# Attention's step on TensorE: value products first, the score tile's transposes behind them

## The chip, the cores and the metric

One NeuronCore of a Trainium2 chip runs the whole kernel as one launch. The metric is device time in microseconds; three timed runs of the kernel before gave 1988.44, 1989.07 and 1994.43 us, so its median is 1989.07 us. PE is TensorE's matmul stream and PEld its weight loads (both come from one instruction queue), DVE is VectorE, ACT is ScalarE, POOL is GpSimd, SP issues the DMAs.

## The reference, cut to what matters

One encoder layer is applied to a prompt of 1024 rows and a sample of 512 rows, each with 16 meta tokens in front, all in fp32:

```python
h = rmsnorm(x, norm1_g);  proj = h @ w_in              # q, k, v of groups A and B
oa = neighbourhood_attn(qa, ka, va, rpb_a)             # 8 heads, 2-D window + meta keys
ob = windowed_gqa(qb, kb, vb, t5_table, sink_b)        # 8 heads, band of 3 blocks + meta keys + sink
x = x + concat(rmsnorm(oa), rmsnorm(ob)) @ w_out
x = x + (silu(h2 @ w_gate) * (h2 @ w_up)) @ w_down     # h2 = rmsnorm(x, norm2_g)
```

For a tile of 128 queries of one head both groups come to the same work: logits against up to three blocks of 128 keys and the meta keys, a bias, exp, the product with the values, and a division by the sum of the exponentials.

## The kernel before, in words

The phases follow each other: norm and projection of the two prompt segments, attention of the prompt (about 308 to 503 us of the trace), norm and projection of the sample, attention of the sample (about 643 to 753 us), output projection, feed-forward. Every fp32 product is made of three fp32r products (high x high, high x low, low x high), so operands are split into a high and a low half, and for the probabilities ACT makes the high half and DVE the low one.

Attention walks over tiles n: 16 heads of 8 tiles in the prompt (n = 0 to 127), 16 heads of 4 tiles in the sample (n = 128 to 191). Two tiles are a duo, four tiles are a group (GROUP = 4). All engines run the same loop over n in program order and meet at semaphores. In step n TensorE does, in this order:

- `scores(n + 1)` (L2063 to L2066): four matmuls into bank (n + 1) % 2;
- the value products of the duo of tiles n - 4 and n - 3, or n - 5 and n - 4 in odd steps (`values`, L2092). Two have 256 columns, for a key block that both tiles use: the high half of the probabilities (`pth`) against 128 value columns, the low half (`ptl`) against 64. Where the duo has a further block on this side, two more with 128 columns follow. An even step waits for `p_lo`: the low half of tile n - 3;
- the transposes of tile m = n - 1 (`turn`, L2070), one for each of its two or three key blocks, into bank 2 + m % 2. They wait for `expd` (the exponentials of tile m) and for `p_lo` of tile m - 2, which frees the bank. The last one raises `p_turned`;
- where m % 4 = 1, ahead of these, `turn_meta` (L2075): the transpose of the group's 64 meta columns (`pmeta`), into a free corner of bank 3; once in two heads `turn_sums` (L2080);
- every fourth step `meta_products` (L2103): eight products of meta probabilities and meta values.

The other engines' part of step n:

- ACT: `exponent(n)` (L1275, after DVE's maximum of tile n), then in steps with n % 4 = 2 `raise_meta` (L1292, `pmhl`), then `raise_p(n - 1)` (L1284, `pth`, out of the bank of transposes), in steps with n % 4 = 3 `copy_out` (L1299). `raise_meta` waits for `p_turned` of n, that is for the last transpose of tile n - 1, though it reads only the meta corner of the bank.
- DVE: `highest(n)` (L1661), in steps with n % 4 = 3 `lower_meta` (L1683, `pmhl`, waits for `p_hi` of tile n - 2), then `lower_p(n - 2)` (L1668, `ptl`), the groups' output adds (L1725), and in the sample `keep_meta` (L1676, `pmeta`; in the prompt POOL does it, L1068).

The order on each engine is written out by hand in these loops; no planner moves anything. In the old order the first value product comes, then `turn_meta`, `turn_sums` and the first transpose, the second value product, the second and third transpose, and then the two further value products.

Of the kernel before, what the change touches and what calls it, by code (L numbers as in the profile page):

```python
# [46 lines left out]
GROUP = 4  # L47
# [13 lines left out]
def blocks_of_tile(t, nt):  # L61
    return range(base_of_tile(t, nt), min(t + 1, nt - 1) + 1)


def hybrid_encoder_layer(nc, x_prompt, x_sample, meta_tokens, t5_table, norm1_g, w_in, qn_a_g, kn_a_g,
# [175 lines left out]
    with ExitStack() as ctx:  # L241
        bank = [ctx.enter_context(nc.psum_tensor(f"bank{i}", [P, 512], F32)) for i in range(8)]

        def sem(name):
            return ctx.enter_context(nc.semaphore(name))
# [22 lines left out]
        turned = sem("turned")  # L268
# [30 lines left out]
        expd = sem("expd")  # L299
        p_turned = sem("p_turned")  # L300
        p_hi = sem("p_hi")
        p_lo = sem("p_lo")
# [62 lines left out]
        def wait(eng, s, v):  # L365

            if not isinstance(v, int) or v > 0:
                eng.wait_ge(s, v)
# [131 lines left out]
        def where(n):  # L500

            h = n // 8 if n < 128 else 16 + (n - 128) // 4
            return h, n - first_tile(h)
# [128 lines left out]
        def pair_beside(m, seq):  # L632

            for pair in range(HEADS_OF[seq][0] // 2, HEADS_OF[seq][1] // 2):
                if first_tile(2 * pair + 2) + 2 == m:
                    return pair
            return None
# [1325 lines left out]
        def _(pe):  # L1963
# [104 lines left out]
            def turn(n, c):  # L2068

                return pe.transpose(bank[2 + n % 2][:, c * P:(c + 1) * P],  # L2070
                                    logit[:, n % (2 * GROUP), MK + c * P:MK + (c + 1) * P], ident[:, :])

            def turn_meta(g):
                pe.wait_ge(meta_kept, g + 1)
                pe.transpose(bank[3][0:64, WIN:WIN + P], pmeta[:, g % 2, :], ident[:, :]).then_inc(m_turned, 1)  # L2075

            def turn_sums(pair):
                nt = Head(2 * pair).nt
                pe.wait_ge(inv_done, 2 * pair + 2)
                pe.transpose(bank[2][0:2 * nt, WIN:WIN + P], rinv[:, 0:2 * nt], ident[:, :]).then_inc(rt_turned, 1)  # L2080
# [27 lines left out]
            def attention(seq):  # L2108
                n0, n1 = TILES[seq]
                pe.wait_ge(q_zero, 1 if seq == "prompt" else 2)  # L2110
                for n in range(n0 - 1, n1 + 5):
                    if n + 1 < n1:
                        scores(n + 1)
                    m = n - 1
                    chunks = 0
                    if n0 <= m < n1:
                        h, t = where(m)
                        chunks = len(blocks_of_tile(t, Head(h).nt))
                    duo, side = (n - 4) // 2, n % 2
                    summed = n0 // 2 <= duo < n1 // 2  # L2120
                    if summed:
                        h, t = where(2 * duo)
                        if 2 * duo == n0:
                            pe.wait_ge(v_lo, 5 * SEGS[seq][-1] + 5)
                            pe.wait_ge(root_done, 13 * SEGS[seq][-1] + 13)
                        pe.wait_ge(p_lo, 2 * duo + 2)
                        fresh = t % GROUP == 0 and side == 0
                        if fresh:
                            wait(pe, o_out, max(2 * duo // GROUP - 3, n0 // GROUP))
                    pair = pair_beside(m, seq)  # L2130
                    beside = m % GROUP == 1 and n0 <= m - 5 < n1
                    for i in range(3):
                        if summed and i < 2:
                            op = values(duo, t + side, i, fresh and i == 0)
                        if i == 0 and (chunks or beside or pair is not None):
                            wait(pe, p_lo, min(m - 1, n1))
                            if beside:
                                turn_meta((m - 5) // GROUP)
                            if pair is not None:
                                turn_sums(pair)  # L2140
                        if i == 0 and chunks:
                            pe.wait_ge(expd, m + 1)
                        if i < chunks:
                            turned = turn(m, i)
                            if i == chunks - 1:
                                turned.then_inc(p_turned, 1)
                    if summed:
                        b = t - 1 if side == 0 else t + 2
                        if 0 <= b < Head(h).nt:
                            for i in range(2):  # L2150
                                op = values(duo, b, i, False)
                        if side == 1:
                            op.then_inc(pv_done, 1)
                    if n % GROUP == 0 and n0 <= n - 8 < n1:
                        meta_products((n - 8) // GROUP)

            for g in (0, 1):
                norm(g)
                project(g)
            attention("prompt")  # L2160
            norm(2)
            project(2)
            attention("sample")


# [167 lines left out]
```

## Time and profile before

| | |
|---|---|
| timed runs | 1988.44, 1989.07, 1994.43 us, median 1989.07 us |
| span of the profiled execution | 1992.9 us; its own time is not listed apart (of the timed runs only 1994.43 us is above this span) |
| PE busy | 1868.3 us, 94% of the span |
| PEld busy | 1678.4 us, 84% |
| DVE, ACT, POOL busy | 1301.1, 996.6, 951.9 us |
| transposes of attention, L2070 | 512, 114.6 us of records, mean 283 ns |
| value products, L2092 | 640 in four forms, means 226 to 375 ns |

Records of matmuls overlap each other, since the engine is pipelined and their ends are modelled; what a matmul costs is read from the distance of one start to the next, best on the weight loads. Idle time that the profile ascribes to "issue" had no releaser that it could tell: for ACT's `pmhl` it is the wait for the semaphore of the transposes. The chain of waits that ended last covers the time from about 755 us on, so for attention the waits and the timeline have to be read.

### The profile page before, as it was taken

Reading aid. Unit: us, or ns where it says so; the run is one execution under the profiler, and the core shown is the slowest. Engines: PE = TensorE matmul, PEld = TensorE weight load, DVE = VectorE, ACT = ScalarE, POOL = GpSimd, SP = SyncE. Lnnn points to the kernel's source line nnn. Section 1 sums busy time; section 2 is a strip of 40 time slices with the busy share of each in tenths; the row PEclk is TensorE's granted clock in tenths of the full one; section 3 lists DMA queues with packets and bytes.
Section 4 is the critical chain, followed back from the end, with each engine's and each line's share of the span. In section 5 each row is a group of like instructions: output and inputs, shape, how many; then the busy total and the mean of one; then the engine's idle time right before and its main releaser. Section 6 shows DMA issues by size and latency. Waiting matters only on the chain.

```text
span 1992.9 us, 35832 instructions
## 1 busy us (share of the span) xinstructions
PE 1868.3 (94%) x12047; PEld 1678.4 (84%) x12047; DVE 1301.1 (65%) x2349; ACT 996.6 (50%) x2069; POOL 951.9 (48%) x807
## 2 busy tenths in 40 slices
PE   5995998999699997997899999999999999999998
PEld 3795777999577885887899999899999989999997
DVE  2566657888465886548666666776666676666664
ACT  3354346888435784336454443535444363544432
POOL 1331335765234652114464554646465564646553
PEclk9997998999799898998999999999999999999999
DMA  4442622444422445011332323253233325323321
GB/s 118 134 142 77 160 78 74 115 127 135 106 84 83 135 138 207 22 63 43 127 106 84 123 87 105 85 191 106 84 111 100 105 86 190 106 84 109 102 84 64
DMA packets 178796, 213.33 MB, mean 107 GB/s; under 512 B 12980, under 2 KB 157860, under 8 KB 178700
## 3 DMA queue, kind: packets, MB, share of 16 engines
q1 hardware_dynamic: 178700, 212.10, 34.2%
q8 instruction: 54, 0.88, 0.2%
q14 instruction: 42, 0.34, 0.1%
HBM read 195.76 MB, written 25.18 MB: 111 GB/s over the span
## 4 chain that ended last, share of the span: by engine, by line
PE 56%; DVE 5%; ACT 2%; issue 2%; POOL 1%; DMA 0%; ACTq 0%; POOLq 0%; DVEq 0%; SPq 0%
PE bank L384 18%; PE bank L385 18%; PE bank L386 18%; DVE mvl L1826 1%; POOL msl L1061 1%; ACT msh L1349 0%; DVE qm L1725 0%; DVE tsum L1822 0%; ACT logit L1275 0%; ACT qm L1299 0%; DVE pmeta L1676 0%; DVE logit L1661 0%; DVE ptl L1668 0%; PE bank L2092 0%; PE bank L2070 0%
## 5 line engine op out<-in xcount | busy, mean ns | idle before, releaser
L384 PE MATMUL bank<-mvh,sth 128*128 128x256 f32 x1848 | 526.7, 285 | 17.4 <-DVE act_f L1842 5.6
L385 PE MATMUL bank<-mvl,sth 128*128 128x256 f32 x1848 | 525.7, 284 | 0.0
L386 PE MATMUL bank<-mvh,stl 128*128 128x256 f32 x1848 | 525.5, 284 | 0.0
L384 PEld LDWEIGHTS bank<-mvh,sth 128*128 128x128 f32 x1848 | 357.5, 193 | 20.5 <-issue 16.7
L385 PEld LDWEIGHTS bank<-mvl,sth 128*128 128x128 f32 x1848 | 357.5, 193 | 1.2
L386 PEld LDWEIGHTS bank<-mvh,stl 128*128 128x128 f32 x1848 | 357.4, 193 | 0.0
L1131 POOL TENSOR_TENSOR dl<-draw,dh 128x1024 fp32r<-128x1024 f32 x66 | 157.9, 2415 | 369.3 <-ACT dh L1442 369.3
L1864 DVE TENSOR_TENSOR y<-bank,y 128x512 f32<-128x512 f32 x264 | 182.4, 691 | 166.9 <-PE bank L386 166.1
L995 POOL TENSOR_TENSOR wl<-wraw,wh 128x1024 fp32r<-128x1024 f32 x54 | 132.6, 2457 | 277.4 <-ACT wh L1186 277.4
L1125 POOL TENSOR_TENSOR stl<-graw,sth 128x512 fp32r<-128x512 f32 x132 | 177.2, 1343 | 102.4 <-ACT sth L1424 98.2
L384 PE MATMUL bank<-dh,acth 128*128 128x512 f32 x528 | 210.8, 399 | 7.7 <-DVE y L1864 5.3
L385 PE MATMUL bank<-dl,acth 128*128 128x512 f32 x528 | 209.6, 397 | 0.0
L386 PE MATMUL bank<-dh,actl 128*128 128x512 f32 x528 | 209.0, 396 | 0.0
L384 PE MATMUL bank<-hth,wh 128*128 128x512 f32 (+2 forms) x512 | 200.3, 391 | 4.6 <-DVEq L379 3.8
L1458 ACT ACTIVATE acth<-act_f 128x512 fp32r<-128x512 f32 x66 | 38.2, 624 | 325.3 <-PE bank L386 317.3
L386 PE MATMUL bank<-hth,wl 128*128 128x512 f32 (+2 forms) x512 | 187.2, 366 | 0.0
L385 PE MATMUL bank<-htl,wh 128*128 128x512 f32 (+2 forms) x512 | 185.9, 363 | 0.0
L1125 POOL TENSOR_TENSOR stl<-uraw,sth 128x512 fp32r<-128x512 f32 x132 | 169.3, 1307 | 4.9 <-ACT sth L1424 4.9
L1591 DVE RECIPROCAL rt_p<-rt_p 128x512 f32<-128x512 f32 (+2 forms) x30 | 84.4, 2826 | 89.4 <-ACT rt_p L1251 89.4
L1275 ACT ACTIVATE logit<-logit,negm 128x274 f32<-128x274 f32 (+1 forms) x192 | 113.8, 593 | 38.3 <-DVE negm L1661 37.3
L384 PEld LDWEIGHTS bank<-dh,acth 128*128 128x128 f32 x528 | 100.3, 190 | 31.0 <-DVE y L1864 6.3
L384 PEld LDWEIGHTS bank<-hth,wh 128*128 128x128 f32 x512 | 98.2, 192 | 30.2 <-issue 6.3
(239 smaller groups left out, 4251.8 us busy)
## 6 DMA issues: line engine op xcount, KB each, us to landing
graw<-in_w_gate SPq DMA_DIRECT2D x33, 1024.0 KB, 5.4
uraw<-in_w_up SPq DMA_DIRECT2D x33, 1024.0 KB, 5.4
draw<-in_w_down SPq DMA_DIRECT2D x66, 512.0 KB, 4.3
wraw<-in_w_in SPq DMA_DIRECT2D x54, 512.0 KB, 3.9
bias_rows<-table_a SPq DMA_DIRECT2D x36, 192.0 KB, 3.1
out<-y SPq DMA_DIRECT2D x12, 512.0 KB, 3.3
bias<-table_b SPq DMA_DIRECT2D x28, 201.0 KB, 2.6
table_a<-line_a_dram SPq DMA_DIRECT2D x8, 576.0 KB
```

Source lines behind the costliest of these rows:

```text
L384: pe.matmul(out, lhs[0], rhs[0], start=start, stop=False, skip_group_check=True)
L385: pe.matmul(out, lhs[0], rhs[1], start=False, stop=False, skip_group_check=True)
L386: return pe.matmul(out, lhs[1], rhs[0], start=False, stop=stop, skip_group_check=True)
L995: pool.tensor_tensor(wl[slot][:, :, :], wraw[slot][:, :, :], f32(wh[slot][:, :, :]), ALU.subtract).then_inc(w_lo, 1)
L1061: pool.tensor_tensor(msl[slot][:, :, :], mix_tile(i, slot), f32(msh[slot][:, :, :]), ALU.subtract).then_inc(ms_lo, 1)
L1125: pool.tensor_tensor(stl[:, i, :, :], standing(raw, i), f32(sth[:, i, :, :]), ALU.subtract).then_inc(st_lo_pool, 1)
L1131: pool.tensor_tensor(dl[j][:, :], draw[j][:, :], f32(dh[j][:, :]), ALU.subtract).then_inc(down_lo, 1)
L1275: act.activation(x, x, ACT.Exp, bias=negm[:, h % 2, t:t + 1], scale=-1.0, accum_out=lsum[:, h % 2, t:t + 1]).then_inc(expd, 1)
L1458: act.activation(acth[:, j, :], act_f[:, j, :], ACT.Copy).then_inc(act_hi, 1)
L1591: op = dve.reciprocal(rt[slot][:, u0:u0 + w], rt[slot][:, u0:u0 + w])
L1826: dve.tensor_tensor(mvl[:, i, :, :], moving(g, i), f32(mvh[:, i, :, :]), ALU.subtract).then_inc(mv_lo, 1)
L1864: dve.tensor_tensor(yt, DOWN_BANK[half][:, :], yt, ALU.add).then_inc(y_add, 1)
```

## The change

The loop over i = 0, 1, 2 in which value products and transposes alternate is split. First come all value products of the step (two or four), then the wait for `p_lo` with `turn_meta` and `turn_sums`, then the wait for `expd` and the two or three transposes. Waits and instructions are the same in kind and number; only their order in TensorE's queue is another. `meta_products` still comes last.

```diff
-                    for i in range(3):
-                        if summed and i < 2:
+                    if summed:
+                        for i in range(2):
                             op = values(duo, t + side, i, fresh and i == 0)
-                        if i == 0 and (chunks or beside or pair is not None):
-                            wait(pe, p_lo, min(m - 1, n1))
-                            if beside:
-                                turn_meta((m - 5) // GROUP)
-                            if pair is not None:
-                                turn_sums(pair)
-                        if i == 0 and chunks:
-                            pe.wait_ge(expd, m + 1)
-                        if i < chunks:
-                            turned = turn(m, i)
-                            if i == chunks - 1:
-                                turned.then_inc(p_turned, 1)
-                    if summed:
                         b = t - 1 if side == 0 else t + 2
                         if 0 <= b < Head(h).nt:
                             for i in range(2):
                                 op = values(duo, b, i, False)
                         if side == 1:
                             op.then_inc(pv_done, 1)
+                    if chunks or beside or pair is not None:
+                        wait(pe, p_lo, min(m - 1, n1))
+                        if beside:
+                            turn_meta((m - 5) // GROUP)
+                        if pair is not None:
+                            turn_sums(pair)
+                    if chunks:
+                        pe.wait_ge(expd, m + 1)
+                    for i in range(chunks):
+                        turned = turn(m, i)
+                        if i == chunks - 1:
+                            turned.then_inc(p_turned, 1)
```

## Rows read from the trace of the kernel before

**Rows 1.** Busy time by stage: window, length, PE, PEld, DVE, ACT, POOL, clock, DMA:
```profile
345.00:497.00 152.00, 151.78 (x1351) 150.60 (x1350) 129.18 (x403) 135.31 (x398) 100.12 (x179) 1.00 0.45 126
675.00:745.00 70.00, 65.38 (x541) 60.31 (x540) 57.91 (x182) 60.95 (x177) 46.46 (x98) 1.00 0.49 148
```

**Rows 2.** Waits, 345 to 506 us: who waited for whom, total, times, longest:
```profile
ACT pmhl L1292 <- issue: 5.0, 20, 0.4
```

**Rows 3.** Timeline of TensorE's weight loads, step n = 66: start, length, what:
```profile
413.39 0.19 PEld L2092 LDWEIGHTS bank<-pth,vhl 128*128 128x128 f32 x1
413.52 0.11 PEld L2075 LDWEIGHTS bank<-ident,pmeta 128*64 128x64 f32 x1
413.62 0.14 PEld L2070 LDWEIGHTS bank<-ident,logit 128*128 128x128 f32 x1
413.73 0.14 PEld L2092 LDWEIGHTS bank<-ptl,vhl 128*64 128x64 f32 x1
413.84 0.26 PEld L2070 LDWEIGHTS bank<-ident,logit 128*128 128x128 f32 x2
414.06 0.19 PEld L2092 LDWEIGHTS bank<-pth,vhl 128*128 128x128 f32 x1
414.17 0.14 PEld L2092 LDWEIGHTS bank<-ptl,vhl 128*64 128x64 f32 x1
414.24 0.19 PEld L2063 LDWEIGHTS bank<-kall,qs_p0h 128*128 128x128 f32 x1
```

**Rows 4.** Timeline across the engines behind the transposes of that step:
```profile
413.95 0.38 PE L2070 MATMUL bank<-ident,logit 128*128 128x128 f32 x2
...
414.42 0.27 ACT L1292 ACTIVATE pmhl<-bank 64x128 fp32r<-64x128 f32 x1 [0.34 <-issue]
...
414.59 0.47 ACT L1284 ACTIVATE pth<-bank 128x384 fp32r<-128x384 f32 x1
...
415.17 0.28 DVE L1683 TENSOR_TENSOR pmhl<-bank,pmhl 64x128 fp32r<-64x128 f32 x1 [0.77 <-ACT pth L1284]
...
415.48 0.56 DVE L1668 TENSOR_TENSOR ptl<-bank,pth 128x384 fp32r<-128x384 f32 x1
...
416.10 0.39 PE L2092 MATMUL bank<-pth,vhl 128*128 128x256 f32 x1
```

**Rows 5.** Weight loads of value products with no transpose between, prompt's end:
```profile
501.64 0.19 PEld L2092 LDWEIGHTS bank<-pth,vhl 128*128 128x128 f32 x1
501.75 0.14 PEld L2092 LDWEIGHTS bank<-ptl,vhl 128*64 128x64 f32 x1
501.87 0.19 PEld L2092 LDWEIGHTS bank<-pth,vhl 128*128 128x128 f32 x1
501.99 0.14 PEld L2092 LDWEIGHTS bank<-ptl,vhl 128*64 128x64 f32 x1
```

**Rows 6.** Timeline of the following group: late transposes, ACT without idle time:
```profile
417.78 0.36 PE L2092 MATMUL bank<-pth,vhl 128*128 128x256 f32 x1
...
418.05 0.30 PE L2070 MATMUL bank<-ident,logit 128*128 128x128 f32 x1
...
420.20 0.26 ACT L1292 ACTIVATE pmhl<-bank 64x128 fp32r<-64x128 f32 x1
```

**Rows 7.** Timeline of the sample: meta transpose, last transposes, `pmhl`, in two groups:
```profile
698.00 0.38 PE L2070 MATMUL bank<-ident,logit 128*128 128x128 f32 x2
...
698.55 0.25 ACT L1292 ACTIVATE pmhl<-bank 64x128 fp32r<-64x128 f32 x1
...
703.34 0.36 PE L2092 MATMUL bank<-pth,vhl 128*128 128x256 f32 x1
...
703.97 0.27 PE L2075 MATMUL bank<-ident,pmeta 128*64 128x128 f32 x1 [0.27 <-DVE pmeta L1676]
...
704.31 0.38 PE L2070 MATMUL bank<-ident,logit 128*128 128x128 f32 x2
...
704.98 0.25 ACT L1292 ACTIVATE pmhl<-bank 64x128 fp32r<-64x128 f32 x1
```

**Rows 8.** Timeline, step n = 63: last transposes of tile 62 and its `raise_p`:
```profile
409.57 0.38 PE L2070 MATMUL bank<-ident,logit 128*128 128x128 f32 x2
...
409.98 0.49 ACT L1284 ACTIVATE pth<-bank 128x384 fp32r<-128x384 f32 x1
```

## The prediction, made before the changed kernel was run

> **What bounds the kernel now.** The change touches only the two attention stages, so I read these first, in the busy time by stage. In the prompt's steady part [rows 1] the weight loads are busy 150.60 of 152 us and the matmuls 151.78, at clock 1.00; ACT has 135.31 and DVE 129.18. TensorE looks full. In the sample's steady part it has 60.31 us of loads in 70, ACT 60.95 and DVE 57.91: no engine is full, and the time must lie in who waits for whom.
>
> Then the waits. In the prompt TensorE has almost none in the list, but ACT has one that matters: `raise_meta` (writes `pmhl`) waited 20 times with no releaser named, 5.0 us in all [rows 2], once in a group of four tiles. What released it is seen in the timeline of step n = 66 [rows 4]. The last two transposes of tile 65 start at 413.95 and end at 414.33; ACT, idle for 0.34 us, starts `pmhl` at 414.42, 0.09 us behind them, as the code asks (it waits for `p_turned`). From there a chain of single instructions runs to TensorE and back: `pmhl` 414.42, `pth` 414.59, DVE's `pmhl` 415.17 (after 0.77 us idle), `ptl` 415.48 to 416.04, and 0.06 us later, at 416.10, the first value product of step 68, which waits for just this `ptl`. From the end of the transposes to that product it is 416.10 - 414.33 = 1.77 us. I read the same 1.76 to 1.77 us in most other groups. So the prompt is a ring, not a full engine: value product of step n = 4j, TensorE's work up to the last transpose of step 4j + 2, 1.77 us across ACT and DVE, value product of step 4j + 4. TensorE fills the 1.77 us with the rest of step 4j + 2, step 4j + 3 and the scores of step 4j + 4, and this filling is only just short. Where the last transpose of a step 4j + 2 ends sets the period.
>
> **The change part by part.** Nothing is removed or added. What is moved: in a step with four value products the two or three transposes move behind the last two (128-column) products; no DMA and no SP or POOL instruction is moved, and DVE and ACT keep their order.
>
> *TensorE's own stream.* I count on the starts of weight loads. Old, step 66 [rows 3], from 413.39: to the meta transpose 0.13, transpose 0.10, value low 0.11, transposes 0.11 and (half of 0.22) 0.11, value high 0.11, value low 0.11, next scores 0.07: 0.85 us. New: value products in a row stand in the last steps of the prompt, where there is nothing to transpose [rows 5]: 0.11, 0.12, 0.12; behind the last, 64-column load 0.07 as before the scores [rows 3]; meta transpose to transpose 0.06 to 0.10 (its own load is 64 columns wide, and 0.10 is what stands behind a 256-column product); then transpose, transpose, scores 0.11 each: 0.11 + 0.12 + 0.12 + 0.07 + (0.06 to 0.10) + 3 x 0.11 = 0.81 to 0.85 us. Without the meta transpose the same sum gives 0.74 to 0.75 for old and new. So a step gains 0 to 0.04 us; I take 0.01. A gain by this alone could be had only where TensorE is the bound.
>
> *Where the last transpose comes.* Old: its load starts at 413.96, 0.57 us behind that of the first value product. New: 0.11 + 0.12 + 0.12 + 0.07 + (0.06 to 0.10) + 0.22 = 0.70 to 0.74. It is 0.13 to 0.17 us later; the two steps ahead of it in the ring give back 0.01 each. I take 0.12 us net, with 0.10 and 0.15 as ends. All steps of the kind 4j + 2 in the middle of a head have four value products, so this comes in every group of the prompt. In steps with two value products the order changes, but the last transpose doesn't move.
>
> *What it costs in the prompt.* Where ACT waited for the transposes the ring closes over them and the period grows by the whole 0.12: `pmhl`, `pth`, `pmhl`, `ptl` and the value product each start 0.12 later, and nothing in between has slack (ACT and DVE wait at each link). The view gives 20 such groups [rows 2]; I add two more near the edges: 22 x 0.12 = 2.6 us. In about every fourth group ACT is the one that is late: there `pmhl` starts at 420.20 without idle time [rows 6], and the transposes had ended about 0.09 earlier than they had to. In that group the first transpose also stood late, 0.27 us behind the value product against some 0.20 elsewhere, as it waited for the exponentials; the new order fills this wait (0.06) with value products. 0.12 - 0.09 - 0.06 is below zero: I count nothing for these.
>
> *What it costs in the sample.* There the period isn't set through TensorE. In one group the transposes end at 704.69 and `pmhl` starts only at 704.98, without idle time on ACT: 0.29 us of slack [rows 7]. TensorE had waited for `pmeta` of DVE: 703.34 to 703.97 against 0.20 without a wait, so 0.43 us. The new order puts three value products into this wait, and the transposes behind it end earlier. But ACT and DVE hand work to each other there without asking TensorE, so the gain hides nothing. In the other kind of group the slack is 698.55 - 698.38 = 0.17 us against a needed 0.09: 0.12 later costs 0.04, a few times. With the last group, which ends the stage, I take 0.2 us.
>
> Sum: +2.6 + 0.2 = +2.8 us; with the ends of the shift 22 x 0.10 = 2.2 and 22 x 0.15 + 29 x 0.02 + 0.4 = 4.3. The profiled execution would go from a span of 1992.9 to 1995.7 us; only the run of 1994.43 us lies above that span, so some 1.5 us lie around it. Against the median of 1989.07 the same sum gives 1991.9 us.
>
> A rule of the Trainium skill speaks against this reading: "Perfetto Trace Analysis", section "Identifying the Most-Contended Engine", takes the busy share of the weight loads as the measure of how near TensorE is to its limit. Here it is 99% in the prompt [rows 1], and by the rule the stage would be bound by the loads, whose sum the order doesn't change. The trace contradicts it in one point: the records overlap (0.19 us long, 0.11 apart, [rows 3]), so a share of 99% leaves room. What the rule would give is the first rival.
>
> **The rivals.**
>
> *TensorE's stream alone is the bound.* For it: 151.78 of 152 us busy. Against it: the value product of step 68 stands exactly 0.06 us behind `ptl`, not behind the scores. Then each step gains 0.01: 192 steps, -1.9 us, 1987.2 us.
>
> *Waits covered pay.* If the sample's PE wait were on its path, each of some 14 groups would give back TensorE time: from the meta transpose to the next scores the old order needs 0.68 us, the new 0.35: 14 x 0.33 = 4.6; with the 1.9 above -6.5 us, 1982.6 us. For it: TensorE visibly stands 0.43 us in the sample's groups [rows 7]. Against it: ACT's `pmhl` in the same group starts 0.29 us after the transposes and without idle time, so what came earlier would only wait longer.
>
> *A second ring through ACT closes (the slower side).* Place: steps 4j + 3. The transposes of tile 62 end at 409.95 and `raise_p` starts at 409.98 [rows 8]: there is no slack. Every other such step of the prompt has four value products, so its transposes come 0.12 us later too; `raise_p`, `copy_out`, DVE's add, its maximum and the exponentials follow. This decides once the delay eats ACT's idle time ahead of the next `pmhl`, 0.34 us in rows 4 but less elsewhere. If it does so everywhere, each of the prompt's 31 groups pays 0.24 instead of 0.12 and the sample's 15 pay 0.12: 7.4 + 1.8 = +9.2 us, 1998.3 us.
>
> **How the numbers follow.** My forecast (the ring over `p_turned`) has a chance of 0.57, with 1990.5 to 1994 us as its own range; the stream alone 0.17; waits covered 0.08; the second ring, in whole or for the larger part, 0.18. The runs of the kernel before differ by 0.3% among themselves, and 0.3% (6.0 us) is about what a measurement can tell from no change: 1983.1 to 1995.0 is "same". The forecast of +2.8 us is thus no change that could be told with certainty. Faster takes most of the third case and a little of the second: 0.07. Slower takes most of the fourth and the upper edge of the forecast: 0.22. Same 0.71. The range reaches to 1985.5 for the second case and half of the third, and to 1996.5 for a part of the fourth.
>
> **What would show it.** Right: in the prompt's steps 4j + 2 the last transpose starts about 0.12 us later behind the first value product; ACT's wait ahead of `pmhl` is there in at least as many groups and longer; the chain from the end of the transposes to the value product is still 1.77 us; the value product of steps 4j stands longer behind its scores, and a group takes 0.1 us more (about 5.6 to 5.7 us). The sample's period is unchanged, its wait ahead of the meta transpose shorter. Wrong: the time between transposes' end and value product shrinks, so that something else had set it; transposes in a row stand further apart than 0.11 us; or the sample's period moves.

## The result, and the profile after

The changed kernel took 1995.61 us (median of 16 runs, 1988.97 to 2002.79) against 1992.04 us for the kernel before (16 runs, 1988.44 to 1994.62). The ratio is 1.0020, with a 95% interval of 1.0011 to 1.0029: +4.0 us, +2.2 to +5.8. By the bound of the prediction (0.3%) this is no change; the sign is sure, and it is the predicted one. Of the 3.7 us between the forecast of 1991.9 and the median after, 3.0 come from the kernel before, whose median was 1989.07 in three runs and 1992.04 in sixteen. 1995.61 us is above the prediction's own range for the ring (1990.5 to 1994 us); that the whole stated range holds it, up to 1996.5, is luck: that end was there for the second ring, which did not come.

The page's head after the change: span, and busy time of each engine.

```profile
span 1993.8 us, 35832 instructions
...
PE 1866.8 (94%) x12047; PEld 1674.8 (84%) x12047; DVE 1300.7 (65%) x2349; ACT 997.8 (50%) x2069; POOL 952.0 (48%) x807
```

The span grew by only 0.9 us, but that hides what happened. From the first scores of the prompt's attention to the last product of the sample's it was 445.5 us before and is 451.7 after: the prompt's attention went from 195.9 to 200.7 us, the sample's from 111.0 to 111.8, and the sample's projection between them, which the change doesn't touch, from 138.6 to 139.1. What lies ahead of and behind this stretch, also untouched, was shorter by 5.3 us in this execution. A single span can't carry an effect of this size. The stage can. From here on I read stages and groups of four tiles; the medians of many runs speak for the whole.

Busy time by stage after (window, length, PE, PEld, DVE, ACT, POOL, clock, DMA), the answer to [rows 1]:

```profile
345.00:497.00 152.00, 149.44 (x1333) 146.69 (x1331) 126.55 (x399) 134.32 (x393) 97.38 (x176) 1.00 0.44 122
675.00:745.00 70.00, 63.80 (x530) 57.69 (x529) 58.37 (x182) 60.24 (x173) 45.77 (x98) 1.00 0.52 157
```

Every engine does less in the same 152 us: 1331 weight loads in place of 1350, 1.4% fewer. TensorE's loads were busy 99% of the window before and are 96.5% now. Waits after, 345 to 506 us (who waited for whom, total, times, longest), the answer to [rows 2]:

```profile
DVE pmhl L1683 <- ACT pth L1284: 18.2, 28, 1.2
...
PEld bank L2092 <- DVE ptl L1668: 5.3, 19, 1.3
ACT pmhl L1292 <- PE bank L2075: 4.3, 8, 1.3
ACT pmhl L1292 <- issue: 3.3, 14, 0.3
...
PE bank L2092 <- DVE ptl L1668: 2.1, 6, 1.1
```

ACT's wait ahead of `pmhl` is split over two lines now (the releaser is sometimes named): 7.6 us in 22 cases against 6.0 in 21. What is new is TensorE's wait for `ptl` ahead of the value products, 5.3 us in 19 cases; before it was 1.4 us in 2.

TensorE's weight loads in step n = 62, a step 4j + 2 in the new order, the answer to [rows 3]:

```profile
408.72 0.19 PEld L2092 LDWEIGHTS bank<-pth,vhl 128*128 128x128 f32 x1
...
408.83 0.14 PEld L2092 LDWEIGHTS bank<-ptl,vhl 128*64 128x64 f32 x1
...
408.95 0.19 PEld L2092 LDWEIGHTS bank<-pth,vhl 128*128 128x128 f32 x1
...
409.07 0.14 PEld L2092 LDWEIGHTS bank<-ptl,vhl 128*64 128x64 f32 x1
...
409.15 0.11 PEld L2075 LDWEIGHTS bank<-ident,pmeta 128*64 128x64 f32 x1
...
409.19 0.36 PEld L2070 LDWEIGHTS bank<-ident,logit 128*128 128x128 f32 x3
...
409.52 0.19 PEld L2063 LDWEIGHTS bank<-kall,qs_p0h 128*128 128x128 f32 x1
```

Start to start: 0.11, 0.12, 0.12, 0.08, 0.04, then three transposes 0.11 apart, 0.80 us in all against 0.85. And the chain that follows it across the engines, the answer to [rows 4]:

```profile
409.30 0.49 PE L2070 MATMUL bank<-ident,logit 128*128 128x128 f32 x3
...
409.88 0.27 ACT L1292 ACTIVATE pmhl<-bank 64x128 fp32r<-64x128 f32 x1 [0.24 <-issue]
...
410.05 0.47 ACT L1284 ACTIVATE pth<-bank 128x384 fp32r<-128x384 f32 x1
...
410.63 0.28 DVE L1683 TENSOR_TENSOR pmhl<-bank,pmhl 64x128 fp32r<-64x128 f32 x1 [0.65 <-ACT pth L1284]
...
410.94 0.56 DVE L1668 TENSOR_TENSOR ptl<-bank,pth 128x384 fp32r<-128x384 f32 x1
...
411.17 0.26 PE L2066 MATMUL bank<-kmeta,qs_p0l 128*128 128x18 f32 x1
...
411.56 0.39 PE L2092 MATMUL bank<-pth,vhl 128*128 128x256 f32 x1
```

The transposes end at 409.79, `pmhl` starts 0.09 behind, and the value product at 411.56: 1.77 us, as before. But the product now stands 0.39 us behind the last scores, where 0.11 is the distance without a wait. On average over the steps 4j of the prompt this wait grew from 0.07 to 0.24 us.

I then cut every group of the steady prompt (26 groups, from the value product of one step 4j to the next) in two: I, from that product to the start of the last transpose of step 4j + 2, which is TensorE's own work; and J, from there to the next product, which is the chain over ACT and DVE. This table is worked out from the timelines of all kernels run (means of the 26 groups), and most verdicts below rest on it. "Closed" counts the groups whose J is within 0.007 us of 2.036, at which it piles up (0.27 from the start to the end of a transpose, then 1.77):

| kernel | I, us | J, us | period, us | closed | first value product to last transpose, steps 4j + 2 |
|---|---|---|---|---|---|
| before | 3.595 | 2.067 | 5.662 | 16 | 0.649 |
| after | 3.676 | 2.050 | 5.726 | 25 | 0.766 |
| e1, change but for steps 4j + 2 | 3.576 | 2.067 | 5.642 | 17 | 0.650 |
| e2, change in steps 4j + 2 alone | 3.702 | 2.049 | 5.752 | 25 | 0.767 |
| e3, transposes first in steps 4j + 2 | 3.329 | 2.240 | 5.569 | 0 | -0.028 |
| e4, transposes first in all steps | 2.967 | 2.535 | 5.502 | 0 | -0.028 |
| e5, old order, meta columns out of the chain | 3.803 | 1.994 | 5.797 | 1 | 0.652 |
| e6, the change, meta columns out of the chain | 3.980 | 1.807 | 5.787 | 0 | 0.769 |
| e7, transposes first, meta columns out of the chain | 2.991 | 2.742 | 5.732 | 0 | -0.029 |
| e8, change in the sample alone | 3.593 | 2.069 | 5.662 | 15 | 0.649 |
| e9, transposes first but for steps 4j | 3.255 | 2.207 | 5.462 | 0 | -0.028 |
| e10, extra copy outside the chain | 3.595 | 2.139 | 5.735 | 15 | 0.650 |
| e11, the same copy in the chain | 3.582 | 2.392 | 5.974 | 0 | 0.647 |
| e12, extra sum in the chain | 3.582 | 2.432 | 6.014 | 0 | 0.648 |

In the sample, two groups after the change, the answer to [rows 7]:

```profile
700.92 0.28 PE L2075 MATMUL bank<-ident,pmeta 128*64 128x128 f32 x1
701.03 0.49 PE L2070 MATMUL bank<-ident,logit 128*128 128x128 f32 x3
701.62 0.27 ACT L1292 ACTIVATE pmhl<-bank 64x128 fp32r<-64x128 f32 x1
...
707.50 0.27 PE L2075 MATMUL bank<-ident,pmeta 128*64 128x128 f32 x1 [0.48 <-DVE pmeta L1676]
707.61 0.49 PE L2070 MATMUL bank<-ident,logit 128*128 128x128 f32 x3
...
708.51 0.26 ACT L1292 ACTIVATE pmhl<-bank 64x128 fp32r<-64x128 f32 x1
```

Where TensorE waits for `pmeta`, the transposes end 0.41 us ahead of `pmhl` (0.29 before): earlier, and used by nobody. In the other kind of group the slack fell from 0.17 to 0.10 us.

One more figure is used below: what TensorE's queue needs by itself. For each instruction of TensorE I take the distance to the next start, and in its place a low distance of the same instruction between the same neighbours, over eight of the traces; the sum per group is an estimate of the stream without waits. It depends on how low a distance one takes (10th to 50th percentile: 5.35 to 5.60 us for the kernel before), so differences between kernels are used, and each is given with its span over these choices.

### The profile page after: what moved, and what is told of

Read it like the earlier page. It is cut to its first block, busy times and chain, and to the rows that moved or that the text cites. A ratio compares the mean times of both kernels' runs of the same rounds, so it can differ in the third digit from the quotient of the medians.

```text
span 1993.8 us, 35832 instructions
## 1 busy us (share of the span) xinstructions
PE 1866.8 (94%) x12047; PEld 1674.8 (84%) x12047; DVE 1300.7 (65%) x2349; ACT 997.8 (50%) x2069; POOL 952.0 (48%) x807
## 4 chain that ended last, share of the span: by engine, by line
PE 56%; DVE 4%; ACT 2%; issue 2%; POOL 1%; DMA 0%; ACTq 0%; POOLq 0%; DVEq 0%; SPq 0%
PE bank L384 18%; PE bank L385 18%; PE bank L386 18%; DVE mvl L1826 1%; POOL msl L1061 1%; PE bank L2092 0%; ACT msh L1349 0%; DVE tsum L1822 0%; ACT logit L1275 0%; DVE qm L1725 0%; ACT qm L1299 0%; PE bank L2070 0%; DVE logit L1661 0%; PE bank L2063 0%; DVE ptl L1668 0%
```

## The experiments

Medians and ratios are against the kernel before, run on the same chip in the same session: 1991.68 us for e1 to e4, 1991.29 for e5 to e8, 1991.51 for e9 to e11, 1990.62 for e12. "Prompt" is the time from the scores of tile 8 to those of tile 125 in the profiled execution, "sample" from tile 140 to 188; before they are 168.50 and 75.67 us, after 171.42 and 76.64. In all of them the step's body is written with a `kind`, and the kernels differ in that line. `before_turns` holds the waits with `turn_meta` and `turn_sums`:

```python
if kind == "tfirst":                      # transposes ahead of all value products
    before_turns(); [turn_one(i) for i in range(3)]
for i in range(3):
    if summed and i < 2: op = own_values(i)
    if kind == "old":                     # the kernel before
        if i == 0: before_turns()
        turn_one(i)
if summed: op = far_values() or op
if kind == "new":                         # the changed kernel
    before_turns(); [turn_one(i) for i in range(3)]
```

**e1 and e2: which steps pay.** The theory puts the whole loss into one step in four.

```diff
 # e1_undo_4j2
-kind = "new"
+kind = "old" if n % GROUP == 2 else "new"
 # e2_only_4j2
-kind = "old"
+kind = "new" if n % GROUP == 2 else "old"
```

> The new order in all steps but those with n % 4 = 2 (their last transpose is what raise_meta waits for), which have the old order. Ring over p_turned (my theory): the last transpose of these steps is back at its old place, 0.12 us earlier, so the prompt's group period falls back to that of the kernel before, 5.59 to 5.60 us where ACT waits (5.66 to 5.70 in the changed kernel), and the time to 0 to -1 us against the kernel before. Rival, a second ring through raise_p of the steps 4j + 3, whose transposes are still late: the loss stays, +2 to +4 us. Rival, TensorE's stream alone: about -1.4 us, and then the changed kernel could not have been slower.

> The old order in all steps but those with n % 4 = 2, which alone have the new one. Ring over p_turned: nearly the whole loss of the changed kernel comes from these 48 steps: +3 to +4 us against the kernel before, group period in the prompt 5.67 to 5.71 us. Rival, second ring through the steps 4j + 3: 0 to +1 us. Rival, stream alone: -0.5 us.

Measured: e1 1991.83 us, ratio 0.9998 (0.9990 to 1.0007), prompt 168.00. e2 1995.56 us, 1.0024 (1.0015 to 1.0032), prompt 171.06, sample 74.94. e2 lost a little more than expected (+4.8 us for +3 to +4). So the loss goes with steps 4j + 2 alone: with them in the old order nothing is lost, though steps 4j + 3 have their transposes late, and with them alone in the new order all of it is there. Waits of e2 in the prompt, read as those of after:

```profile
DVE pmhl L1683 <- ACT pth L1284: 19.8, 28, 1.3
...
ACT pmhl L1292 <- PE bank L2075: 4.8, 8, 1.3
PEld bank L2092 <- DVE ptl L1668: 4.5, 16, 1.2
ACT pmhl L1292 <- issue: 4.0, 14, 0.3
```

Again 22 waits ahead of `pmhl`. The second ring of the prediction, through steps 4j + 3, is refuted for this kernel: e1 keeps everything that it needs and costs nothing. e1 also shows the small gain of TensorE's stream: I falls from 3.595 to 3.576 us, 0.02 in the two steps of the ring that keep the new order.

**e3 and e4: the same knob turned the other way.** If a later last transpose costs, an earlier one must gain, until something else binds.

```diff
 # e3_early_4j2
-kind = "old"
+kind = "tfirst" if n % GROUP == 2 else "old"
 # e4_early_all
-kind = "old"
+kind = "tfirst"
```

> The old order, but in steps with n % 4 = 2 all transposes come before all value products, the opposite of the change. Ring over p_turned: their last transpose comes 0.2 to 0.25 us earlier than in the kernel before, and the period falls by what ACT was idle ahead of raise_meta, at most 0.16 to 0.4 us, until TensorE's own stream or ACT binds: 20 groups x 0.1 to 0.2 us = -2 to -4 us against the kernel before; the value products of steps 4j then no longer stand behind ptl, but behind the scores. Rival, stream alone: 0 us, the sum of the loads is the same. Rival, second ring: 0 us.

> In every step all transposes come before all value products. Ring over p_turned: as with the steps 4j + 2 alone, -2 to -4 us against the kernel before, since the other steps' transposes are not in the ring. But there first transposes now stand nearer to the exponentials they need (0.2 us behind them in some steps of the kernel before), and where these come late all value products wait behind them: up to +0.1 us in every fourth group of the prompt and +0.2 in the sample's groups, so between -3 and +2 us. Rival, second ring through raise_p of steps 4j + 3: this one gains more than early transposes in steps 4j + 2 alone, -5 us or more.

Measured: e3 1987.59 us, 0.9977 (0.9966 to 0.9987), prompt 166.08, sample 75.08. e4 1985.65 us, 0.9969 (0.9956 to 0.9981), prompt 163.86, sample 75.46. Against the kernel before that is -4.6 us for e3 and -6.2 us for e4. e3's expectation holds for the time, though the last transpose came 0.68 us earlier, not 0.2 to 0.25. e4's missed: -3 to +2 us was expected, and -5 us or more was the mark of the second ring. Work and instructions are the same as before; only the place of the transposes is another. Busy time of e3 in the prompt, columns as above:

```profile
345.00:497.00 152.00, 152.00 (x1373) 150.52 (x1371) 132.77 (x410) 136.83 (x406) 101.09 (x179) 1.00 0.45 127
```

This is the row to set beside [rows 1]: the loads are busy 150.52 us against 150.60, and 1371 of them fit in against 1350. The busy share said "full" in both. The chain in e3, timeline across the engines:

```profile
413.28 0.49 PE L2070 MATMUL bank<-ident,logit 128*128 128x128 f32 x3
...
413.86 0.27 ACT L1292 ACTIVATE pmhl<-bank 64x128 fp32r<-64x128 f32 x1
...
414.60 0.28 DVE L1683 TENSOR_TENSOR pmhl<-bank,pmhl 64x128 fp32r<-64x128 f32 x1 [0.39 <-ACT pth L1284]
...
414.92 0.56 DVE L1668 TENSOR_TENSOR ptl<-bank,pth 128x384 fp32r<-128x384 f32 x1
...
415.75 0.37 PE L2092 MATMUL bank<-pth,vhl 128*128 128x256 f32 x1
```

`ptl` ends at 415.48 and the value product starts at 415.75, 0.27 us later where the closed ring has 0.06: it stands behind its scores, not behind `ptl`. The ring is open (no group closed), and the gain stops at 0.09 us a group although the last transpose is 0.68 earlier: from there on the value product is held by TensorE's own queue. That queue is itself 0.06 us a group shorter than before (by the estimate of the stream, at every percentile), so about a third of the 0.09 is the room that the open ring leaves, and two thirds is a saving of TensorE's own that only the open ring lets through.

Why e4 gained more than e3 is seen in e9 (below), which keeps the old order in steps 4j and has the same speed as e4. From e3 to e9 a group falls from 5.569 to 5.462 us, by 0.107, and by the estimate the stream alone falls by 0.07 to 0.11. Steps 4j + 3 also play a part in the waits: ACT's `raise_p` waited for the transposes 12 times in e3 and once in e9 (prompt, 345 to 506 us):

```profile
ACT pth L1284 <- PE bank L2070: 2.5, 12, 0.3
```
```profile
ACT pth L1284 <- PE bank L2070: 0.3, 1, 0.3
```

But TensorE stands only 0.01 us a group at the value product of steps 4j in e3, so I read most of e4's surplus as TensorE's own spacing and not as a second ring. No run moves the transposes of steps 4j + 3 alone, so the share of the two isn't shown.

**e5, e6 and e7: cut the ring in another place.** `raise_meta` waits for the last transpose only because it must not read its bank while TensorE writes there. Moved to steps 4j + 3, behind a wait that is long met, it leaves the chain, and then the order of the change should cost nothing. The same edit stands in three kernels with `kind` old, new and tfirst.

```diff
 # ACT, raise_meta and where it is called
-act.wait_ge(p_turned, min(GROUP * g + 6, 128 if g < 32 else 192))
+act.wait_ge(p_lo, min(GROUP * g + 6, 128 if g < 32 else 192))
-if n % GROUP == 2 and n0 <= n - 6 < n1: raise_meta((n - 6) // GROUP)
+if n % GROUP == 3 and n0 <= n - 7 < n1: raise_meta((n - 7) // GROUP)
 # DVE: lower_meta behind lower_p(n - 2) in place of ahead of it
 # TensorE, steps 4j, ahead of the transposes (bank 3 must be free)
+pe.wait_ge(m_lo, (n - 8) // GROUP + 1)
```

> The order of the kernel before, but the meta columns leave the ring: ACT raises them a step later (n % 4 = 3, behind the exponentials, when tile n - 2 has its low half), DVE lowers them behind lower_p, and the transposes of steps 4j wait for that. Ring over p_turned: from the end of the last transpose of step 4j + 2 to the value product of 4j + 4 there are then only raise_p and lower_p, 0.04 + 0.47 + 0.10 + 0.56 + 0.06 = 1.23 us in place of 1.77, so this wait of TensorE goes and the period falls until TensorE's stream or ACT binds: -1 to -3 us against the kernel before. Against this, the first transpose of steps 4j may now stand up to 0.2 us for the meta columns. If the ring is not the cause, 0 us.

> The changed order with the meta columns out of the ring in the same way. Ring over p_turned: with 0.54 us of slack the 0.12 us by which the last transpose is late cost nothing, so the change's price, +4 us between the two orders, falls to between -2 and +1 us (this kernel against the one with the old order and the same edit), and this kernel is as fast as or faster than the kernel before. Rival, a second ring through raise_p of the steps 4j + 3: the changed order stays +2 to +4 us behind the old one. Rival, values in a row or transposes in a row cost TensorE more by themselves: the same +2 to +4.

> All transposes before all value products in every step, and the meta columns out of the ring. Both shorten the same ring, so they do not add up: against the kernel with early transposes alone (6 us below the kernel before) -1 to +1 us. If the early transposes in steps 4j, where all work now waits for the meta columns, hold TensorE up by 0.2 to 0.4 us a group, it is slower than that one by up to +4 us in the prompt.

Measured: e5 1998.17 us, 1.0033 (1.0018 to 1.0048), prompt 172.03, sample 77.42. e6 1999.23 us, 1.0038 (1.0024 to 1.0052), prompt 171.84, sample 78.14. e7 1995.60 us, 1.0020 (1.0011 to 1.0030), prompt 170.38, sample 77.42. One half of the expectation held: between e5 and e6, old and new order, the price of the change is gone from the prompt (171.84 against 172.03). The other half, that the cut is cheap, missed: e5, in the old order, lost 6.6 us. The chain in e5 (its lines of TensorE are numbered one higher):

```profile
463.58 0.26 PE L2067 MATMUL bank<-kmeta,qs_p0l 128*128 128x18 f32 x1
463.62 0.25 ACT L1292 ACTIVATE pmhl<-bank 64x128 fp32r<-64x128 f32 x1
...
463.69 0.36 PE L2093 MATMUL bank<-pth,vhl 128*128 128x256 f32 x1
...
463.90 0.28 DVE L1683 TENSOR_TENSOR pmhl<-bank,pmhl 64x128 fp32r<-64x128 f32 x1 [0.84 <-ACT pmhl L1292]
464.21 0.58 DVE L1661 CUSTOM_DVE_ANT_0 logit<-bank,bias 128x402 f32<-128x402 f32 x1
...
464.28 0.30 PE L2071 MATMUL bank<-ident,logit 128*128 128x128 f32 x1 [0.23 <-issue]
```

The value product is now 0.11 us behind its scores: that wait is gone. In its place DVE waits 0.84 us for ACT's late `pmhl`, with the next maximum queued behind it, and TensorE's first transpose, which must wait for DVE's `pmhl` to free the bank, stands 0.59 us behind the value product. One wait was exchanged for two. So e5 and e6 show that the order of the change is free in the prompt once the ring isn't closed over it: I grows by 0.177 us a group and J falls by 0.187. e7 is still 1.65 us shorter than e5 there (without the edit the same order was 4.6 us shorter). All three missed in their level: e5 was expected at -1 to -3 us and lost 6.6, e6 was to be no slower than the kernel before, and e7, expected within 1 us of e4 or up to 4 us behind it, is 10 us behind. As a way to open the ring the edit is worse than before.

**e8: the sample by itself.** The theory gives the sample 0.2 us; the rival of covered waits gives it a gain.

```diff
-kind = "old"
+kind = "new" if seq == "sample" else "old"
```

> The changed order in the sample's attention alone, the old one in the prompt. Ring over p_turned: the sample has slack (0.29 us where 0.09 are needed) in most groups, so +0.2 us as predicted, at most +1 us; the trace of the changed kernel shows the sample's steady part 1.1 us longer. If more than 2 us of the loss came from here, my account of the sample is wrong.

Measured: 1990.69 us, 0.9997 (0.9986 to 1.0007); prompt 168.51, sample 76.16 (75.67 before). No time is gained or lost that can be measured. Kernels with the same order in this stage differ in their traces: after had 76.64, and e10, with one copy a group more than the kernel before, 75.51. I don't explain the 1.0 us of after's trace any further.

**e9: transposes first wherever nothing waits for the value products first.** In steps 4j e4 sets the transposes ahead of the value products; e9 leaves those steps in the old order.

```diff
-kind = "old"
+kind = "old" if n % GROUP == 0 else "tfirst"
```

> All transposes before all value products in every step but those with n % 4 = 0, which keep the old order. In the kernel with early transposes in every step the value products of steps 4j stand some 0.34 us later behind the scores than without a wait, because the transposes are before them; the p_lo wait is the same for both. Ring over p_turned: the ring then closes over the scores of steps 4j and ACT, and where the first value product stands in steps 4j is of no matter: within 1.5 us of the kernel with early transposes everywhere (6 us below the kernel before). If the early transposes of steps 4j are what brought it from -4 (steps 4j + 2 alone) to -6 us, this one gives -4.

Measured: 1984.43 us (1982.63 to 1987.43), 0.9962 (0.9948 to 0.9976), the fastest of all; prompt 164.05, sample 75.66. This version beats both kernels, by 0.38% the one before. The expectation, within 1.5 us of e4, held: it is 0.07% (1.4 us) faster by the two ratios, whose intervals overlap, and not back at e3's level, where it would be if e4's early transposes in steps 4j had brought its surplus. Its busy time in the prompt:

```profile
345.00:497.00 152.00, 151.38 (x1394) 150.64 (x1393) 133.28 (x417) 137.54 (x411) 101.01 (x180) 1.00 0.45 127
```

1393 loads in 150.64 us of busy time, where 150.60 us held 1350 in the kernel before.

**e10, e11 and e12: the same work outside and inside the chain.** DVE gets one small instruction a group more, that nobody reads. In e10 it stands ahead of `lower_meta`, where DVE waits for ACT anyway; in e11 and e12 directly behind it, ahead of `lower_p`, inside the chain. If the ring is closed, e10 costs nothing and the other two their length.

```diff
 if n % GROUP == 3 and n0 <= n - 7 < n1:
+    dve.tensor_copy(probe[:, :], ident[:, 0:96])                      # e10 only
     lower_meta((n - 7) // GROUP)
+    dve.tensor_copy(probe[:, :], ident[:, 0:96])                      # e11 only
+    dve.tensor_tensor(probe[:, :], ident[:, 0:96], ident[:, 0:96], ALU.add)   # e12 only
```

> The kernel before with one idle copy more on DVE in each group (128 x 96 elements, out of the identity into an unused buffer, an estimated 0.1 to 0.25 us by DVE's other small operations), put directly ahead of lower_meta, where DVE waits 0.3 to 0.8 us for ACT anyway. Ring over p_turned: DVE's wait there takes it in, 0 us (at most +1). Rival, DVE's total work or its share is what counts: the same loss as with the copy behind lower_meta.

> The same copy, put directly behind lower_meta and ahead of lower_p, so inside the chain from the last transpose to the value product of step 4j. Ring over p_turned: this chain grows from 1.77 us by the copy, and the prompt's groups grow by nearly the same; with 0.1 to 0.2 us in some 24 of 31 groups +2 to +5 us, in the manner of the change, and the sample by less or the same. Rival, TensorE's own stream is the bound and the changed order cost TensorE time by itself: 0 us.

> The kernel before with an idle sum of two operands (128 x 96 elements) behind lower_meta and ahead of lower_p, in place of the idle copy. Of 26 copies in the prompt's steady part six had stood for 1.0 to 1.1 us beside a long operation of POOL, 6.0 us in all, so that kernel's +11 us do not price the ring. The kernel's own two-operand instructions on DVE show no such stand. Ring over p_turned: each group's chain from the last transpose to the value product grows by the sum's distance to lower_p, an estimated 0.13 to 0.2 us, and the prompt by 2 to 4.5 us, +2.5 to +5.5 us in all against the kernel before. If TensorE's stream were the bound: 0 us. If the sum stands beside POOL as the copy did: +8 us or more.

Measured: e10 1994.53 us, 1.0018 (1.0006 to 1.0031), prompt 170.52. e11 2003.01 us, 1.0054 (1.0039 to 1.0068), prompt 176.71. e12 2001.93 us, 1.0059 (1.0045 to 1.0073), prompt 178.37. The order is as the ring has it, but the sizes missed, all upward: e10 +3.6 us for 0 to +1, e11 +10.8 for +2 to +5, e12 +11.7 for +2.5 to +5.5. For e12 the expectation had named +8 us or more, should the sum stand beside POOL as the copy had done, and it did. The added instruction's own durations (ns least, median, longest) in e10, e11 and e12:

```profile
L1711 DVE COPY probe<-ident x48: 160/205/1296, 324.0 to 752.4; 128x96 f32<-128x96 f32 x48
```
```profile
L1712 DVE COPY probe<-ident x48: 209/210/1282, 326.8 to 763.8; 128x96 f32<-128x96 f32 x48
```
```profile
L1712 DVE TENSOR_TENSOR probe<-ident x48: 257/259/1301, 327.7 to 764.3; 128x96 f32<-128x96 f32 x48
```

The median is what I had reckoned with, the longest is five to six times that. One such stand, in e11:

```profile
374.58 2.51 POOL L1057 TENSOR_TENSOR qm<-qm,rinv_q 128x512 f32<-128x512 f32 x2
...
375.70 0.28 DVE L1684 TENSOR_TENSOR pmhl<-bank,pmhl 64x128 fp32r<-64x128 f32 x1 [0.30 <-ACT pth L1285]
...
376.01 1.15 DVE L1712 COPY probe<-ident 128x96 f32<-128x96 f32 x1
...
377.09 0.55 DVE L1669 TENSOR_TENSOR ptl<-bank,pth 128x384 fp32r<-128x384 f32 x1
...
377.69 0.39 PE L2094 MATMUL bank<-pth,vhl 128*128 128x256 f32 x1 [0.90 <-DVE ptl L1669]
```

The copy starts at 376.01 and ends at 377.16, 0.07 us behind POOL's pair of products, whose end is at 377.09. Six of the 26 steady groups have this. In the other 20 the distance from DVE's `pmhl` to `ptl` grew from 0.316 us to 0.442 in e11 and 0.491 in e12, and the least J from 2.032 to 2.150 and 2.200: +0.12 and +0.17 for +0.13 and +0.18 in the chain. The cleanest comparison is the 15 groups that were closed before and have no such stand: their periods together changed by -0.02 us in e10, +1.70 in e11 and +2.46 in e12, so 0.00, 0.11 and 0.16 us each, for a copy ahead of the chain and 0.13 and 0.18 us inside it. The six groups with a stand added 6.4 us in e11 and in e12. e10's copies stood too, in the same six groups (0.61 to 0.81 us, 3.1 us too much); that is more than DVE's wait there could take in, and cost 2.3 us.

## Why the prediction was right, and where its sizes were off

**The ring.** Right, and shown in three ways: the loss follows the order in steps 4j + 2 (e1, e2); an earlier last transpose opens the ring and gains (e3), though by the estimate of the stream some two thirds of this gain is TensorE's own saving; and an instruction put into the chain lengthens the least J by nearly its own length while I stays, and the same instruction ahead of the chain costs nothing where it isn't held up by POOL (e10, e11, e12). J keeps its floor of 2.036 us in 16 groups before and in 25 of 26 after.

**Where the last transpose comes.** 0.117 us later (0.649 to 0.766), against the 0.13 to 0.17 worked out: the meta transpose's load passes on after 0.04 us, not 0.06 to 0.10. The two steps ahead gave back 0.02 (e1's I) to 0.04 (after's I: 0.117 - 0.081), where I had 0.01 each. In the 16 groups closed before, the period grew by 0.092 us on average, against 0.12 taken; the lower end of 0.10 would have been nearer.

**The count.** I had 22 groups that pay and every fourth at nothing. Of the 26 steady groups 16 were closed within 0.007 us, eight had 0.04 to 0.07 us of slack in J, and two lay apart. The 16 paid 1.47 us together. The eight paid 0.05: in them J shrank to its floor while I grew, so "nothing" was right for them, though there were more of them than I had counted. The other two paid 0.15. Sum 1.7 us for the 2.6 predicted: the mis-sized terms are the shift (0.09 for 0.12) and the number (18 for 22). In the upper end of the sum the term 29 x 0.02 had no row behind it, and no run shows it.

**TensorE's stream.** Predicted gain 0 to 0.04 us a step, 0.01 taken. From value product to value product the steps 4j + 1 got shorter by 0.043 us (1.230 to 1.187) and the steps 4j longer by 0.009, and a step with the meta transpose needs 0.80 us for its last part in place of 0.85. By the estimate of the stream a group's own work for TensorE got shorter by 0.05 to 0.09 us, while its period grew by 0.064: TensorE needs less and the kernel is slower. What steps outside the ring gained comes back as a longer wait at the value product, as the forecast had it. So the busy share of the loads doesn't tell the last per cents of TensorE's room here: 150.60 us before, 150.64 in e9, and 3% more loads done. The rule of the Trainium skill that the prediction weighed ("Perfetto Trace Analysis", "Identifying the Most-Contended Engine") points at TensorE, which does bind once the ring is open (e3). But its 99% left room for 3% more loads by the order alone, and it would have had the change cost nothing.

**The sample.** 0.2 us predicted; e8, with the change there alone, gives -0.6 us by its ratio (-2.8 to +1.4), which holds the forecast and can't tell it from nothing. TensorE's mean wait for `pmeta` fell from 0.29 to 0.16 us over 13 groups, and neither the stage nor the time gained by it. "Waits covered pay" had 4.6 us for this, outside e8's interval.

**What was missing.** The steady prompt gives 1.7 us, the measured total 4.0 (2.2 to 5.8). In the trace the first groups of the prompt (steps 7 to 20) add 1.3 us. 1.0 us of this lies in two steps: steps 15 and 16 took 4.35 us after (from 339.2 on) and 3.32 before (from 339.9 on). A stretch of 2.2 us in them, after (window, length, busy PE, PEld, DVE, ACT, POOL, clock, DMA):

```profile
339.20:341.40 2.20, 2.20 (x14) 2.20 (x12) 2.10 (x7) 1.55 (x6) 0.24 (x1) 0.50 0.03 7
```

and the same time in the kernel before:

```profile
339.20:341.40 2.20, 2.12 (x20) 1.92 (x19) 2.10 (x7) 1.55 (x5) 0.00 (x0) 1.00 0.02 7
```

The granted clock was 0.50, the lower of its two levels (1.2 GHz), and 12 loads stand in it in place of 19. Of the 14 executions that were traced, only e9's has the same dip (0.81 on average from 337 to 346 us, as in after); the others have 1.00 there. In e2 the first groups cost only 0.3 us. So 1.0 of the 1.3 us isn't the ring's, and the remaining 0.3 us fits three more groups that pay as the steady ones do. Whether the new order makes the dip more likely isn't decided. Over whole runs the mean clock was 0.9686 in the 16 runs after and 0.9702 in 26 runs of the kernel before, a difference that is within what the runs scatter; by the slope among these 26 (0.26 us for 0.001) it would be worth some 0.4 us.

e2's steady groups paid 26 x 0.090 = 2.3 us, more than after's, as its steps 4j and 4j + 1 kept the old order. The ring's part is what is shown: 1.7 us in the steady groups of after and 2.3 in e2, of 4.0 and 4.8 us by their ratios. That the forecast of +2.8 us lies inside the measured interval is in part luck: it had 2.6 us for the ring in the prompt, where 1.7 to 2.0 us are shown, and what makes up the difference to 4.0 us was not in it. What e2 loses beyond its 2.3 us, what after loses beyond the ring and the dip, and the sample's 1.0 us in after's trace stay open.

**The rivals.** TensorE's stream alone as the bound: refuted by the sign (by the estimate its own work got shorter, and the time longer) and by e11 and e12, which leave TensorE's instructions alone and lengthen the period; e3 speaks less clearly, since its order also saves TensorE time. Waits covered: e8. The second ring: e1, for this kernel; where the first ring is open (e3) it isn't tested apart. The whole case against the first rival could have been had from J alone, by listing it for all groups before predicting: a time that repeats to 0.007 us in 16 groups isn't a queue.

## What to carry to other kernels

An engine whose weight loads are busy 99% of the time can still be one link of a latency ring. Look for a wait that repeats to a few hundredths of a microsecond, cut the period there, and ask which instruction of the "full" engine releases the chain: it should come first in its step, and work that nobody waits for behind it. Here that order of the same instructions gained 0.23% in the releasing steps alone (e3) and 0.38% in three steps of four (e9), and the opposite one lost 0.20%.

Before adding or moving an instruction in such a chain, see what stands beside it on the other engines in every group, not in the median one.

## What the runs showed of the hardware that I had not expected

A DVE copy or sum of 128x96 whose operands are all in SBUF took 0.21 or 0.26 us in most groups, and 1.06 to 1.30 us in six of 26, each time beside POOL's products of 1.27 us (L1057). In e10 the six took 0.61 to 0.81 us. In all 18 cases the product of POOL had started first, and the DVE record ended 0.07 us (the copies) or 0.11 to 0.12 us (the sums) behind its end. DVE's `pmhl`, which reads one operand from PSUM, took its usual 0.28 us beside the same POOL instruction (375.70, above). The Trainium skill, "SBUF — State Buffer", section "SBUF: two separate sides", names a port pair shared by DVE and GpSimd as an exclusive lock that one instruction holds for its whole length; on DVE's side it counts instructions with two SBUF inputs and those in a two-port mode. These rows agree with it; no run here separates that lock from another cause.

The spacing of TensorE's loads depends on the pair and on what stands around it, not on the load alone. Behind a load of 128 columns it was 0.11 to 0.13 us in the rows shown. Behind a value low half of 64 columns it was 0.08 when a meta transpose followed and 0.12 when a value high half followed (408.83 to 408.95, above). The same pair, meta transpose and first transpose, stood 0.10 apart in the old order [rows 3], behind a product of 256 columns, and 0.04 in the new one.
